# Expert weights read as one 8 KB run per partition, with strided matmul operands in return

### Which function is being tuned?

```python
for e in range(N_EXPERTS):                       # 32
    he = jax.nn.silu(hf @ w_gate[e]) * (hf @ w_up[e])     # (1024, 256) each
    out = out + combine[:, e:e + 1] * (he @ w_down[e])    # (256, 1024)
```

### What does the change do?

Partition p now takes 8 neighbouring rows of w_gate and w_up (8p to 8p+7) instead of rows p, p+128 and so on; in memory these 8 rows are one run of 8 KB. For w_down it takes rows 2p and 2p+1, also 8 KB. The tiles in SBUF keep their shapes. So that the products still meet the right rows, the gather takes every eighth feature as its stationary operand, and `gate_up` takes every second gate and up column as its moving operand.

```diff
 def load_gu(e, s, signal):
     for j, w in enumerate((w_g, w_u)):
-        sp.dma_start(egu[s][:, :, j, :], row(w, e).rearrange("a (k p) c -> p (a k) c", p=P)).then_inc(signal, 16)
+        sp.dma_start(egu[s][:, :, j, :], row(w, e).rearrange("a (p k) c -> p (a k) c", p=P)).then_inc(signal, 16)
 def load_d(e, s, signal):
-    sp.dma_start(ed[s][:, :, :], row(w_d, e).rearrange("a (k p) c -> p (a k) c", p=P)).then_inc(signal, 16)
+    sp.dma_start(ed[s][:, :, :], row(w_d, e).rearrange("a (p k) c -> p (a k) c", p=P)).then_inc(signal, 16)
...
-    last = pe.matmul(bk[:, 0:T], part[:, i, k * P:k * P + P], gsel[:, i, j * T:j * T + T],
+    last = pe.matmul(bk[:, 0:T], part[:, i, k:D:KD], gsel[:, i, j * T:j * T + T],
...
-    last = pe.matmul(b_gu[s][j * CAP:(j + 1) * CAP, 0:FE], xb[:, s, k, :], egu[s][:, k, :, j * P:(j + 1) * P],
+    last = pe.matmul(b_gu[s][j * CAP:(j + 1) * CAP, 0:FE], xb[:, s, k, :], egu[s][:, k, :, j:FE:2],
```

### What does the profiler show before the change?

One profiled execution on the slowest core, in us unless ns is written; L12 is line 12 of the kernel. 1 busy time (PEld: TensorE's weight loads), 2 busy tenths in 40 slices (PEclk: granted clock), 3 DMA queues, 4 the chain that ended last, 5 costly groups with the idle time before them and its releaser, 6 DMA issues.

```text
span 905.0 us, 12721 instructions
## 1 busy us (share of the span) xinstructions
PE 821.2 (91%) x5000; PEld 646.6 (71%) x5000; DVE 383.7 (42%) x742; ACT 272.4 (30%) x509; POOL 79.9 (9%) x101
## 2 busy tenths in 40 slices
PE   5899999999989999999999959998888888887995
PEld 3789799798689699899998847654444445454873
DVE  3659233644473354694456468211111111112433
ACT  5445341221121142533443333231121221213332
POOL 3000120210300120100000150000000000000211
PEclk9999999999799699999999979999998998998997
DMA  9443422553432452445544095799999999997001
GB/s 285 111 139 94 121 77 87 204 157 93 173 93 73 152 186 79 168 143 145 171 151 140 1 322 178 248 368 363 369 367 364 369 365 367 369 364 299 1 1 58
DMA packets 133456, 176.75 MB, mean 195 GB/s; under 512 B 6227, under 2 KB 117171, under 8 KB 133412
## 3 DMA queue, kind: packets, MB, share of 16 engines
q1 hardware_dynamic: 127956, 155.99, 53.2%
q0 software_dynamic: 5456, 20.15, 6.2%
HBM read 165.15 MB, written 10.97 MB: 195 GB/s over the span
## 4 chain that ended last, share of the span: by engine, by line
PE 65%; SPq 11%; DVE 9%; DMA 9%; ACT 4%; issue 2%; POOL 0%; DVEq 0%; ACTq 0%
PE bank L557 9%; PE bank L558 9%; PE bank L559 9%; DMA egu<-in_w_up_dram 8%; SPq L487 6%; PE bank L853 6%; SPq L484 5%; PE bank L963 4%; PE bank L691 3%; PE bank L706 3%; PE bank L864 2%; ACT w_hi L1014 2%; DVE w_lo L1426 2%; PE bank L824 2%; PE bank L650 2%
## 5 line engine op out<-in xcount | busy, mean ns | idle before, releaser
L853 PE MATMUL bank<-egu,xb 128*64 128x256 f32 x1024 | 138.7, 429 | 35.1 <-DMA egu<-in_w_up_dram 31.9
L1426 DVE TENSOR_TENSOR w_lo<-wring,w_hi 128x1024 fp32r<-128x1024 f32 x84 | 102.6, 1225 | 132.1 <-ACT w_hi L1014 131.8
L557 PE MATMUL bank<-h_hi,w_hi 128*128 128x320 f32 x448 | 140.3, 313 | 10.3 <-DVE w_lo L1426 5.4
L1014 ACT ACTIVATE w_hi<-wring 128x1024 fp32r<-128x1024 f32 x84 | 88.5, 1057 | 192.6 <-PE bank L559 187.7
L853 PEld LDWEIGHTS bank<-egu,xb 128*64 128x64 f32 x1024 | 89.1, 154 | 75.7 <-issue 26.1
L558 PE MATMUL bank<-h_lo,w_hi 128*128 128x320 f32 x448 | 140.8, 314 | 0.0
L559 PE MATMUL bank<-h_hi,w_lo 128*128 128x320 f32 x448 | 139.6, 311 | 0.0
L557 PEld LDWEIGHTS bank<-h_hi,w_hi 128*128 128x128 f32 x448 | 85.9, 192 | 14.2 <-issue 7.4
L558 PEld LDWEIGHTS bank<-h_lo,w_hi 128*128 128x128 f32 x448 | 85.7, 191 | 0.1
L559 PEld LDWEIGHTS bank<-h_hi,w_lo 128*128 128x128 f32 x448 | 85.7, 191 | 0.0
L1814 DVE TENSOR_TENSOR sg<-sg,bank 128x128 f32<-128x128 f32 x32 | 9.2, 288 | 134.6 <-ACT sg L1189 134.6
(11 more groups left out here) (390 smaller groups left out, 1316.7 us busy)
## 6 DMA issues: line engine op xcount, KB each, us to landing
wring<-in_w_in_dram SPq DMA_DIRECT2D x32, 1024.0 KB, 5.6
egu<-in_w_gate_dram SPq DMA_DIRECT2D x32, 1024.0 KB, 11.2
egu<-in_w_up_dram SPq DMA_DIRECT2D x32, 1024.0 KB, 13.6
ed<-in_w_down_dram SPq DMA_DIRECT2D x32, 1024.0 KB, 12.4
cbuf<-in_state_mlstm_C_dram POOLq DMA_DIRECT2D x4, 2048.0 KB, 8.6
out_dram<-cbuf POOLq DMA_DIRECT2D x4, 2048.0 KB, 7.7
wring<-in_w_sout_dram SPq DMA_DIRECT2D x4, 1024.0 KB, 5.2
wring<-in_w_a_dram SPq DMA_DIRECT2D x4, 1024.0 KB, 5.2
```

Of the source, the lines that this page charges most:

```text
L557: pe.matmul(bk[:, 0:T], w[:, k, 0, :], hi[:, k, 0:T], start=(k == 0), stop=False)
L853: last = pe.matmul(b_gu[s][j * CAP:(j + 1) * CAP, 0:FE], xb[:, s, k, :], egu[s][:, k, :, j * P:(j + 1) * P], start=(k == 0), stop=(k == KD ...
L1014: last = act.activation(hi[:, :, c, :], w[:, :, c * P:c * P + P], ACT.Copy)
L1426: last = dve.tensor_tensor(lo[:, :, a], w[:, :, a], hi[:, :, c, :].bitcast(F32), ALU.subtract)
```

### How long did it take before?

| | before |
|---|---|
| median of 3 runs (lowest, highest) | 906.3 us (901.84, 906.77) |
| span of the profiled execution | 905.0 us |
| TensorE matmul busy | 821.2 us (91%) |
| VectorE / ScalarE busy | 383.7 us (42%) / 272.4 us (30%) |
| DMA | 176.75 MB, mean 195 GB/s |
| packets under 2 KB / under 8 KB / all | 117171 / 133412 / 133456 |

### What did the forecast say?

The prediction took the weight stream of the expert stage to bound the kernel. From 906.3 us it subtracted 17 for faster gate and up loads and added 3 for the gather: about 893 us, range 882 to 913.

### Faster or slower?

The edit cost 1.2% of the run time.

| | before | after |
|---|---|---|
| median of 4 runs (lowest, highest) | 906.37 us (901.84, 906.77) | 915.75 us (913.65, 917.14) |
| span of the profiled execution | 905.0 us | 913.8 us |
| packets under 2 KB / under 8 KB / all | 117171 / 133412 / 133456 | 117171 / 125220 / 129360 |

The kernel became slower: ratio 1.0115, 95% interval 1.0079 to 1.0151, some 9 us.

The account below looks back on a forecast made before the run.

Parts of the forecast that it names:

- the 17 us of the stream: Expert stage: gate and up at about 395 instead of 355 GB/s over 166 us of the 241 us stream save 17 us.
- the 3 us of the gather: Gather ahead of the stream: taking every eighth column in its 96 weight loads may be slower; 3 us allowed.
- The weight stream sets the pace: Expert stage: the weight transfers set the pace, 3.15 MB per expert in 8.57 us at 367 GB/s.
- If the read side sets the rate: Gate and up loads: with 8 KB reads and 1 KB writes they run at about 395 GB/s, saving 17 us.
- I count nothing for w_down: w_down loads in the expert stream: no saving counted for their change.
- A load can grow by 126 ns unseen: Gather: a 188 ns weight load beside a 314 ns product can grow by 126 ns without costing time.
- They count in full: Gather: its allowed 3 us add fully to the time, because it comes ahead of the unbroken weight stream.
- The every-second-column product "free": Gate/up product in the expert stage: taking every second column as operand was expected to cost nothing.
- The way to slower that was named: 1 KB writes save nothing in the stream, gather loads double to 376 ns, costing 6 us: 912 us; slower had chance 0.21.

### Why was the prediction wrong?

The prediction said 893 us (882 to 913): the read side would lift the weight stream and save 17 us, and a dearer gather would cost 3. Measured were 915.75 us. The main cause of the slowdown is the gather: its stationary operand, read at every eighth float, made each weight load 339 ns instead of 188, and the two gather calls 23.5 us instead of 14.2 us, at a point where the weight stream stands still until they are done. The kernel before with that one edit took 913.55 us beside 905.36; the changed kernel with that edit taken back took 904.61. The saving that should have outweighed it did not come: two terms failed, the 17 us of the stream (1.5 measured) and the 3 us of the gather (9.35 measured).

Point by point:

- **"The weight stream sets the pace" held.** After the change, too, the chain of the expert stage ends in a 13.64 us wait for a w_up transfer and one last gate/up product.
- **"If the read side sets the rate" failed, and it was the step that turned the sign.** By this step gate and up, read in 8 KB runs, would move at some 395 instead of 355 GB/s. The prediction itself noted that their writes to SBUF stay 1 KB pieces, and then let the reads decide. The change left 117171 packets under 2 KB, as before. With the gather put back, 8 KB reads and 1 KB writes of gate and up moved 369 GB/s and took 904.61 us; 1 KB reads and 8 KB writes moved 367 and took 905.63; 8 KB on both sides moved 421 and took 874.92. So a transfer here goes in packets of the shorter run; the term was 17 us, and the stream became 1.5 us shorter. The Trainium skill, "DMA: Bandwidth & Descriptors", section "Why a DMA increments its semaphore by 16 and not by 1", says that one descriptor moves one contiguous run of the last dimension; the packet counts agree if a run has to be contiguous on both sides: 65,536 packets under 2 KB disappeared only when both sides had 8 KB runs.
- **"I count nothing for w_down" was wrong in small.** Only w_down got longer packets, 8 KB instead of 4 KB. An estimate from two rates: before, each of the 16 DMA engines carries 144 packets per expert (128 of 1 KB, 16 of 4 KB) in 3.146 MB / 367 GB/s = 8.57 us; with 8 KB on both sides 24 packets in 3.146 / 421 = 7.47 us; that is 1.10 us / 120 = 9.2 ns for each packet beside its bytes. The change removes 8 of them, 0.07 us per expert, which makes 370 GB/s; 370 were measured. The price of 1 KB packets had been sized too low as well. It was estimated from two short stretches, 360 GB/s with mostly 1 KB packets and 393 with mostly 4 KB ones, which were put at 355 and 395; both sides long gave 421.
- **"A load can grow by 126 ns unseen" failed.** It set the gather's weight load (188 ns) beside the recorded length of a product (314 ns). But 48 products took 7.19 us, one every 150 ns: they overlap, and their recorded length is no room to hide in. Nor had the weight loads idle time left: from 550 to 557 us, in the first call, one was under way in 6.72 of 7.00 us before the change. After the change one product came every 248 ns (11.92 / 48). So 151 ns more per load made 97 ns more per product on average (9.35 us / 96), where 3 us were allowed for all.
- **"They count in full" held, with an extra.** The gather's added time was to count in full because the gather comes ahead of the unbroken stream. While the second gather call and the product behind it ran late, the DMA stood idle: 0 GB/s from 574 to 586 us, where before its pause was over and it moved 291. The product itself took 5.29 us instead of 3.67; the granted clock was 0.86 from 574 to 586 us and 1.00 before. From the first gather's start to the start of the last gate/up product: 9.35 for the gather, 0.18 and 1.62 for the two products ahead of the stream, -1.54 for the stream, together 9.6 us, as the chains have it (266.49 and 276.09 us).
- **The every-second-column product "free": held, but for the two ahead of the stream.** At full clock it takes 3.77 us per expert instead of 3.60, and the stream does not become longer by it. The first two products, which the stream waits for, cost 0.18 us more each (3.85 instead of 3.67 in the run with the new loads alone).
- **The way to slower that was named** had both mechanisms, 1 KB writes that set the rate and a dearer gather, and gave 912 us. It was the one that happened. A slower kernel was given a chance of only 0.21, and the gather in it was priced at 6 us by the same hidden-load argument: it took loads of 376 ns for that, and loads of 339 ns already cost 9.35 us.

### What carries over to other kernels?

Before counting on longer runs, compare both ends of the transfer: in this kernel a longer run on one end alone brought nothing clear of noise (ratio 0.9982 for reads, 1.0006 for writes), and on both ends 30 us. Those 30 us were measured with the old gather; a kernel with both ends long and the gather in the matching order was not run. An estimate adds the 8.2 us that the strided gather cost by itself (913.55 - 905.36) to 874.92 and gives some 883 us. A layout that makes a load contiguous is paid for where the other operand must follow: look at whether that operand is a weight load, how many bytes apart its columns come to lie, and whether the stage waits for it. To judge if a dearer weight load hides, take the time per product of a whole call (7.19 us / 48) and the idle time of the weight loads in it, not the length of one record.

### What did the runs show of the hardware?

- A 128-column float32 weight load took 188 ns with neighbouring columns, 194 to 195 ns with columns 8 bytes apart and 339 ns with columns 32 bytes apart. The Trainium skill, "SBUF — State Buffer", section "Door 1: The DMA port swizzle", states 16-byte lines in SBUF, of which a reader needs two hits each for full rate. The three loads agree with it nearly: 195 ns, with two columns in a line, is 4% above 188, and 339 ns, with one, is 80% above. That the lines are the cause was not shown by itself; a step of 16 bytes was not tried.
- One core's weight stream reached 421 GB/s with 8 KB packets and 367 with mostly 1 KB ones; each packet cost about 9.2 ns beside its bytes (an estimate from these two rates, with which the 370 GB/s of the changed kernel agree).
- In two runs, the changed kernel and the kernel before with the strided gather alone, the granted clock fell after the second gather call. TensorE had been busy 11.00 of 11.00 us from 566 to 577, then 1.03 of 3.00 us while it waited for the gathered tokens, and the next stretch was granted 0.72 and 0.70, a mix of the 2.4 and 1.2 GHz levels. In the kernel before it paused as long at this point (from 569.0 to 571.1 us, against 577.6 to 579.6) and kept 1.00. From the changed kernel:

```profile
566.00:577.00 11.00, 11.00 (x47) 11.00 (x47) 4.05 (x7) 3.07 (x7) 0.00 (x0) 1.00 0.60 191
577.00:580.00 3.00, 1.03 (x6) 0.72 (x7) 0.80 (x3) 0.44 (x1) 0.00 (x0) 0.89 0.00 0
580.00:585.00 5.00, 5.00 (x34) 3.17 (x32) 0.25 (x1) 0.04 (x1) 0.00 (x0) 0.72 0.00 0
```

Why the clock fell in one case and not in the other was not tried. It is worth about 1.4 us of the 9: the second product took 5.29 us, and 3.85 at full clock with the same operands.
